# Who makes the low weight parts of an odd head: two of four moved from VectorE to GpSimd

## The chip, the cores and the metric

The kernel runs on one core of a Trainium2 chip. The metric is the device time of one execution in microseconds (us), the lower the better. PE is TensorE, PEld its weight load, DVE is VectorE, ACT is ScalarE, POOL is GpSimd and SP the engine that issues most transfers.

## The reference, cut to what matters

A trunk of two layers over 512 tokens of width 1024, all in float32. Layer 0 (even) mixes by a state-space scan and window attention; layer 1 (odd) by an mLSTM cell with 16 heads of size 128. Each layer then has an expert lookup and a gated embedding. The change lies in the odd mixer alone:

```
proj = h @ w_in                       # q, k, v, o and two gates
qk = silu(causal_dwconv(concat[q, k], conv_w, conv_b))
hc = mlstm_cell(q, k * 128 ** -0.5, v, ig, lf)      # per head, chunked
hc = rmsnorm(hc, head_norm)
return (sigmoid(o) * hc) @ w_out
```

Per head that is four projections of 1024 to 128 (in the kernel's order k, q, v, o), two causal convolutions of four taps, decay weights, scores, weighted values, a norm and an output gate.

## The kernel before

Matmuls need float32 accuracy from the rounded format fp32r, so every 128x1024 block of weights (a *unit*) is split: ScalarE rounds it to a high part (`split_hi`, line 163), and another engine subtracts that from the raw block to get the low part (`split_lo` on VectorE, line 169; `split_lo_pool` on GpSimd, line 176, the same subtraction). A product (`product`, line 191) is then 24 matmuls: 8 tiles times high·high, high·low and low·high. There are two slots for high and low parts, so ScalarE may split unit u once the product of unit u-2 is done, and four slots for raw blocks, which SP refills when the low part of the unit before in the slot is made. The semaphore `w_lo_ready` counts the low parts in the order of the units, and the product waits on that count.

The odd mixer works head by head. Head 0 is done ahead of a loop; the loop, written as one program per engine, runs over heads n = 1 to 15. TensorE's order in one pass is:

```
lin(n, 0); output(n); lin(n, 1); lin(n, 2); turn(n); lin(n, 3); scores(n); values(n)
```

`lin(n, j)` is projection j of head n (j = 0 k, 1 q, 2 v, 3 o); `output(n)`, `turn(n)` finish the head before it (weighted values, and four transposes of its normed rows); `scores(n)` and `values(n)` begin head n's cell. `lin(n, 3)` writes the PSUM bank of `lin(n, 1)`, and so waits until VectorE has read that bank in `conv(n, 1)` (line 2480).

VectorE's `lo(n, j)` makes the low part of the unit *after* projection j: `lo(n, 1)` is that of `lin(n, 2)`, and `lo(n, 3)` that of the next head's `lin(n+1, 0)`. VectorE's order is `lo(n,0)`, `conv(n,0)` (line 2480, then 440 and 442), `lo(n,1)`, `mean(n)` (lines 2495 to 2502, tiny 128x4 steps), `args` (2535), `normed` (2511), `lo(n,2)`, `conv(n,1)`, `taken_v`, `lo(n,3)`, `gate` (2519), `low` (2526, low part of the gated rows), `taken_o` (2543), `weigh` (2550 to 2557). ScalarE's order is `split(n,0)`, `silu(n,0)`, `split(n,1)`, `squares(n)` (2397), a root, `split(n,2)`, `weights` (2418), `silu(n,1)`, `split(n,3)`, `hi(n)` (2406), `sigmoid(n)`; a `split(n, j)` makes the high part that `lo(n, j)` then subtracts. `silu(n,0)` waits for the end of `conv(n,0)`.

GpSimd makes some low parts ahead of the loop; in the loop it only issues one broadcast of a row per head (line 2289), after `args` of the head before.

Of the kernel before, what the change touches and what calls it, by code (L numbers as in the profile page):

```python
# [32 lines left out]
RAW = 4  # L33
# [4 lines left out]
HEADS = 16  # L38
# [193 lines left out]
class Start:  # L232
# [71 lines left out]
    def gpsimd(self, pool):  # L304
        p, g, const = self.p, self.p.nc.gpsimd, self.const
        g.memset(p.ident[:, :], 0.0).then_inc(self.cleared.sem, 1)
        g.memset(p.ones[:, :], 1.0).then_inc(const.sem, 1)
        pool.wait_ge(self.cleared.sem, self.cleared.at(1))
        g.affine_select(out=p.ident[:, :], in_=p.ident[:, :], compare_op=ALU.not_equal,
                        fill=1.0, base=0, pattern=[[-1, P]], channel_multiplier=1).then_inc(const.sem, 1)  # L310
        g.memset(p.incl[:, :], 1.0).then_inc(self.cleared.sem, 1)
        g.memset(p.after[:, :], 1.0).then_inc(self.cleared.sem, 1)
        g.iota(p.iota[:, :], pattern=[[1, P]], base=0, channel_multiplier=0,
               allow_small_or_imprecise_dtypes=True).then_inc(const.sem, 1)
        g.iota(p.token[:, :], pattern=[[0, 1]], base=GT, channel_multiplier=1,
               allow_small_or_imprecise_dtypes=True).then_inc(const.sem, 1)
        pool.wait_ge(self.cleared.sem, self.cleared.at(3))
        g.affine_select(out=p.incl[:, :], in_=p.incl[:, :], compare_op=ALU.is_ge,
                        fill=0.0, base=0, pattern=[[1, T]], channel_multiplier=-1).then_inc(const.sem, 1)
        g.affine_select(out=p.after[:, :], in_=p.after[:, :], compare_op=ALU.is_ge,  # L320
                        fill=0.0, base=-1, pattern=[[-1, P]], channel_multiplier=1).then_inc(const.sem, 1)
# [1866 lines left out]
class OddMixer:  # L2188
# [79 lines left out]
    def gpsimd(self, pool):  # L2268
        p, g = self.p, self.p.nc.gpsimd
        p.split_lo_pool(pool, self.u0 + 1, (self.u0 + 1) % RAW)  # L2270
        pool.wait_ge(self.norm.ss.sem, self.norm.ss.at(DK))
        g.memset(self.r["one"], 1.0)
        g.memset(self.qk[:, :, 0:CONV - 1], 0.0)
        g.memset(self.vb[:, :, :], 1.0)
        p.split_lo_pool(pool, self.u0 + 2, (self.u0 + 2) % RAW)
        g.memset(self.W[:, :, :], 0.0).then_inc(self.cleared.sem, 1)
        for n in range(2, 4):
            p.split_lo_pool(pool, self.u0 + n + 1, (self.u0 + n + 1) % RAW)
        pool.wait_ge(self.cleared.sem, self.cleared.at(1))
        pool.wait_ge(self.gin.sem, self.gin.at(3))  # L2280
        g.tensor_scalar(self.rsel[:, :], self.negG[:, :], p.ident[0:HEADS, 0:1], None, ALU.mult
                        ).then_inc(self.se.sem, 1)
        pool.dma_start(self.held, self.negG[:, :]).then_inc(self.kept.sem, 16)
        p.split_lo_pool(pool, self.u0 + 5, (self.u0 + 5) % RAW)
        pool.wait_ge(self.kept.sem, self.kept.at(16))
        for n in range(1, HEADS):
            if n > 1:
                pool.wait_ge(self.ag.sem, self.ag.at(4 * n))
            pool.dma_start(self.row[:, :], self.held[n:n + 1, :].to_broadcast([P, T])).then_inc(self.bc.sem, 16)
        pool.wait_ge(self.se.sem, self.se.at(1))  # L2290
        pool.wait_ge(self.added.sem, self.added.at(1))
        self.after.pool_sums(pool)
# [175 lines left out]
    def vector(self, dve):  # L2468
        p, v, h0, o0, W, r, sm = self.p, self.p.nc.vector, self.h0, self.o0, self.W, self.r, self.sm
# [2 lines left out]
        negG, cols, qk, tmp, rstd = self.negG, self.cols, self.qk, self.tmp, self.norm.rstd  # L2472

        def lo(n, j):
            p.split_lo(dve, n * 4 + h0 + j + 1, (h0 + j + 1) % RAW)

        def conv(n, j):

            dve.wait_ge(used.sem, n * 4 + h0 + j + 1)
            v.tensor_tensor(qk[:, j, CONV - 1:], p.ps[:, j, :], rstd, ALU.mult).then_inc(self.taken.sem, 1)  # L2480
            dve.wait_ge(self.taken.sem, n * 3 + self.taken.base + j + 1)
            if j:
                dve.wait_ge(self.si.sem, n * 2 + self.si.base + j)
            tile = n + (HEADS if j == 0 else 0)
            conv_steps(p.nc, link, qk[:, j, :], [tmp[:, k % 2, :] for k in range(CONV)],
                       [p.par[:, bass.ds(tile * CONV + COLS["od_conv_w"] + k, 1)] for k in range(CONV)],
                       p.par[:, bass.ds(tile + COLS["od_conv_b"], 1)]).then_inc(self.cv.sem, 1)

        def mean(n):

            dve.wait_ge(self.nu.sem, n + self.nu.base)
            dve.wait_ge(self.sq.sem, n * 4 + self.sq.base)
            den = p.ps[:, 2:4, 0:260].rearrange("p b (j e) -> p b j e", e=130)[:, :, :, P]
            s4 = [sm[:, k, :] for k in range(5)]
            link(v.tensor_copy(s4[1].rearrange("p (b j) -> p b j", b=2), den))
            link(v.scalar_tensor_tensor(out=s4[2], in0=s4[1], scalar=-1.0, in1=s4[1], op0=ALU.mult, op1=ALU.max))
            link(v.tensor_tensor(s4[2], s4[2], self.emc[:, :], ALU.max))
            link(v.reciprocal(s4[1], s4[2]))
            link(v.scalar_tensor_tensor(out=s4[2], in0=s4[0], scalar=1.0 / P, in1=s4[1], op0=ALU.mult,
                                        op1=ALU.mult))  # L2500
            link(v.tensor_tensor(s4[2], s4[2], s4[1], ALU.mult))
            v.tensor_scalar(s4[3], s4[2], EPS, None, ALU.add).then_inc(self.ms.sem, 1)

        def normed(n):

            s4 = [sm[:, k, :] for k in range(5)]
            dve.wait_ge(self.ro.sem, n + self.ro.base)
            link(v.reciprocal(s4[4], s4[3]))
            link(v.tensor_tensor(s4[4], s4[4], s4[1], ALU.mult))
            num = p.ps[:, 2:4, 0:260].rearrange("p b (j e) -> p b j e", e=130)[:, :, :, 0:P]  # L2510
            v.tensor_tensor(self.hnb[:, :, :].rearrange("p (b j) e -> p b j e", b=2), num,
                            s4[4].rearrange("p (b j) -> p b j", b=2).unsqueeze(3).to_broadcast([P, 2, 2, P]),
                            ALU.mult).then_inc(self.hn.sem, 1)
# [9 lines left out]
        def low(n, half, slot):  # L2523
            dve.wait_ge(self.yh.sem, n + self.yh.base)
            y = self.y(half)
            v.tensor_tensor(y[1][:, slot, :], self.yf[:, :], y[0][:, slot, :].bitcast(F32), ALU.subtract
                            ).then_inc(self.yl.sem, 1)

        def taken_v(n):
            dve.wait_ge(used.sem, n * 4 + h0 + 3)  # L2530
            v.tensor_tensor(self.vT[:, :], p.ps[:, 0, :], rstd, ALU.mult).then_inc(self.taken.sem, 1)

        def args(n, spread):
            for s in range(TT):
                v.tensor_scalar(W[:, s, s * P:], spread[:, s * P:], cols[:, 0, s, bass.ds(n, 1)], 0.0,
                                ALU.add, ALU.min).then_inc(self.ag.sem, 1)

        def floors(n):
            v.tensor_copy(self.emc[:, :], cols[:, 1, :, bass.ds(n, 1)].rearrange("p j o -> p (j o)"))
# [59 lines left out]
        def body(n, half, i):  # L2599
            link.enter(i, self.STEP)  # L2600
            lo(n, 0)
            conv(n, 0)
            lo(n, 1)
            mean(n)
            dve.wait_ge(self.bc.sem, n * 16 + self.bc.base)
            args(n, self.row[:, :])
            normed(n)
            floors(n)
            lo(n, 2)
            conv(n, 1)  # L2610
            taken_v(n)
            lo(n, 3)
            gate(n)
            low(n, half, i)
            taken_o(n)
            weigh(n)
            link.leave(HEADS // 2 - half)
        self.loops(dve, body)

        def ahead(k):  # L2620
            p.split_lo(dve, o0 + k + 1, (o0 + k + 1) % RAW)

        def evict(k):
            half, q = OUT_UNITS[k]
            if half == 1:
                dve.wait_ge(used.sem, o0 + k + 1)
                v.tensor_tensor(p.x[:, q, :], p.ps[:, self.OUT_BANK[q], :], p.x[:, q, :], ALU.add
                                ).then_inc(self.added.sem, 1)
        ahead(0)
        mean(HEADS)  # L2630
        normed(HEADS)
# [155 lines left out]
```

## Time and profile before

| what | us |
|---|---|
| median of 3 timed runs | 3873.95 (3873.43 to 3877.39) |
| the profiled execution, its own time | 3893.15 |
| its span | 3891.5 |
| one head in the loop (2077.75 to 2105.17) | 27.42 |

The profiled execution is 19.2 us (0.5%) longer than the median of the timed runs, and 1.65 us longer than its span. Start times in the views count from the start of the span. An instruction's own line is the line number behind its engine's name; where a helper records it, that is the helper's line.

### The profile page before, as it was taken

What the parts mean: (1) busy time and instruction counts of PE and PEld (TensorE: products, weight loads), DVE (VectorE), ACT (ScalarE), POOL (GpSimd) and SP (SyncE); (2) the same over time, 40 slices, a digit from 0 to 9 for tenths busy, and PEclk for the clock granted to TensorE, in tenths of its full rate; (3) what the DMA queues carried; (4) which work ended last, traced back from release to release, by engine and by line L of the source; (5) the groups of instructions that cost most, each with busy time, mean ns of one, the idle gap of its engine ahead of it and who ended that gap; (6) DMA issues with size and microseconds to landing.
All of it is one profiled execution on the core that took longest, in us unless ns stands there. A gap on an engine that the chain in (4) does not pass through costs nothing.

```text
span 3891.5 us, 60334 instructions
## 1 busy us (share of the span) xinstructions
PE 3833.1 (98%) x18945; PEld 3308.9 (85%) x18945; DVE 2804.0 (72%) x5198; ACT 1878.9 (48%) x3594; POOL 1667.1 (43%) x1769
## 2 busy tenths in 40 slices
PE   9998999999999999999999999999999999999998
PEld 7665888888888999999788888888888888999997
DVE  4647799778742688887777774998777724778876
ACT  3747433577743333335555553333777733333334
POOL 0311335778720566651200001436877702556641
PEclk9999999999999999999999999999999999999999
DMA  9547466555556899994588873334555656999972
GB/s 275 170 150 191 163 208 202 196 197 187 192 211 203 295 359 362 356 352 145 173 237 236 241 211 114 106 122 154 204 187 191 223 198 215 344 339 360 363 279 92
DMA packets 547288, 875.95 MB, mean 225 GB/s; under 512 B 40593, under 2 KB 384785, under 8 KB 543281
## 3 DMA queue, kind: packets, MB, share of 16 engines
q1 hardware_dynamic: 458688, 605.81, 47.8%
q0 software_dynamic: 51568, 201.04, 14.0%
q10 hardware_dynamic: 36864, 67.13, 4.6%
q8 instruction: 75, 1.23, 0.1%
q14 instruction: 93, 0.75, 0.1%
HBM read 745.57 MB, written 262.21 MB: 259 GB/s over the span
## 4 chain that ended last, share of the span: by engine, by line
PE 86%; issue 5%; DVE 4%; ACT 3%; POOL 1%; another core or an unknown queue 0%; DMA 0%; ACTq 0%; DVEq 0%; SPq 0%; POOLq 0%
PE ps L191 77%; PE ps L1768 2%; ACT first_scaled L1787 1%; DVE own_sum L1636 1%; POOL w_lo L176 1%; PE ps L2332 1%; PE ps L2311 1%; ACT w_hi L163 1%; PE ps L1269 1%; PE ps L2082 1%; DVE w_lo L169 1%; PE ps L614 0%; PE ps L615 0%; PE ps L600 0%; DVE gate_group L1697 0%
## 5 line engine op out<-in xcount | busy, mean ns | idle before, releaser
L163 ACT ACTIVATE w_hi<-w_raw 128x1024 fp32r<-128x1024 f32 x692 | 732.3, 1059 | 1209.7 <-PE ps L191 891.8
L169 DVE TENSOR_TENSOR w_lo<-w_raw,w_hi 128x1024 fp32r<-128x1024 f32 x583 | 717.2, 1230 | 670.2 <-ACT w_hi L163 539.9
L191 PE MATMUL ps<-h_hi,w_hi 128*128 128x512 f32 (+1 forms) x3072 | 1155.9, 376 | 18.2 <-DVE w_lo L169 7.9
L191 PE MATMUL ps<-h_hi,w_lo 128*128 128x512 f32 (+1 forms) x3072 | 1143.3, 372 | 0.0
L191 PE MATMUL ps<-h_lo,w_hi 128*128 128x512 f32 (+1 forms) x3072 | 1142.0, 372 | 0.0
L191 PE MATMUL ps<-y_hi,w_hi 128*128 128x512 f32 (+1 forms) x2368 | 871.4, 368 | 8.2 <-DVE w_lo L169 6.4
L191 PE MATMUL ps<-y_hi,w_lo 128*128 128x512 f32 (+1 forms) x2368 | 867.9, 367 | 0.0
L191 PE MATMUL ps<-y_lo,w_hi 128*128 128x512 f32 (+1 forms) x2368 | 867.3, 366 | 0.0
L191 PEld LDWEIGHTS ps<-h_hi,w_hi 128*128 128x128 f32 x3072 | 577.9, 188 | 110.6 <-issue 13.2
L191 PEld LDWEIGHTS ps<-h_hi,w_lo 128*128 128x128 f32 x3072 | 577.7, 188 | 82.2
L191 PEld LDWEIGHTS ps<-h_lo,w_hi 128*128 128x128 f32 x3072 | 578.1, 188 | 78.5 <-issue 2.2
L1749 POOL TENSOR_SCALAR second_hot<-iota,token_keys 128x128 fp32r<-128x128 f32 x768 | 540.6, 718 | 0.0
L191 PEld LDWEIGHTS ps<-y_hi,w_hi 128*128 128x128 f32 x2368 | 446.0, 188 | 63.7 <-DVE w_lo L169 8.9
L191 PEld LDWEIGHTS ps<-y_hi,w_lo 128*128 128x128 f32 x2368 | 445.3, 188 | 53.6
L191 PEld LDWEIGHTS ps<-y_lo,w_hi 128*128 128x128 f32 x2368 | 445.8, 188 | 50.8
L1607 POOL DMA_INDIRECT own_act<-acts,own_act_at x256 | 296.3, 1157 | 417.1 <-DMA acts<-gelu 339.7
L1617 POOL DMA_INDIRECT own_rows<-value_rows,own_row_at x256 | 317.5, 1240 | 298.2 <-DVE own_sum L1636 235.6
L176 POOL TENSOR_TENSOR w_lo<-w_raw,w_hi 128x1024 fp32r<-128x1024 f32 x109 | 284.6, 2611 | 313.1 <-ACT w_hi L163 313.1
L1787 ACT ACTIVATE first_scaled<-first_hot,token_keys 128x128 fp32r<-128x128 f32 x1344 | 404.5, 387 | 0.3 <-DVE first_scaled L1719 0.2
L1636 DVE SCALAR_TENSOR_TENSOR own_sum<-own_rows,own_act,own_sum 128x1024 f32<-128x1024 f32 x254 | 325.3, 1281 | 3.9 <-DVE own_sum L1636 0.5
L1190 ACT ACTIVATE gelu<-ps 128x512 f32<-128x512 f32 x256 | 150.9, 589 | 294.3 <-PE ps L191 293.7
L1718 DVE TENSOR_SCALAR first_hot<-iota,token_keys 128x128 f32<-128x128 f32 x768 | 182.8, 306 | 70.0 <-PE ps L1768 37.9
(376 smaller groups left out, 3555.4 us busy)
## 6 DMA issues: line engine op xcount, KB each, us to landing
value_rows<-in_v SPq DMA_DIRECT2D x256, 512.0 KB, 5.9
w_raw<-in_u SPq DMA_DIRECT2D x256, 512.0 KB
w_raw<-in_v SPq DMA_DIRECT2D x256, 512.0 KB
acts<-gelu ACTq DMA_DIRECT2D x256, 256.0 KB, 2.2
gates<-gate_group POOLq DMA_DIRECT2D x28, 2048.0 KB, 8.0
blocks<-acts SPq DMA_DIRECT2D x256, 192.0 KB
blocks<-gates SPq DMA_DIRECT2D x96, 512.0 KB
w_raw<-in_od_in SPq DMA_DIRECT2D x65, 512.0 KB
```

The lines of the kernel that those rows point to most:

```text
L163: self.nc.scalar.activation(self.wh[:, slot % SPL, :], self.raw[:, slot, :], ACT.Copy).then_inc(self.sig("w_hi_ready").sem, 1)
L169: self.nc.vector.tensor_tensor(self.wl[:, slot % SPL, :], self.raw[:, slot, :], self.wh[:, slot % SPL, :].bitcast(F32), ALU.subtract).then ...
L176: self.nc.gpsimd.tensor_tensor(self.wl[:, slot % SPL, :], self.raw[:, slot, :], self.wh[:, slot % SPL, :].bitcast(F32), ALU.subtract).then ...
L191: ins = self.nc.tensor.matmul(out, a[:, s, w], b[:, k, :], start=first and j == 0 and m == 0, stop=last and j == n - 1 and m == 2)
L1190: p.nc.scalar.activation(self.ga[:, s, :], p.ps[:, s, :], ACT.Gelu).then_inc(self.ge.sem, 1)
L1607: pool.indirect_dma_start(self.act[:, k:k + 1], None, self.acts, bass.IndirectOffsetOnAxis(ap=self.act_at[:, k:k + 1], axis=0)).then_inc(s ...
L1617: pool.indirect_dma_start(self.ring[:, r, :], None, self.rows.rows, bass.IndirectOffsetOnAxis(ap=self.row_at[:, k:k + 1], axis=0)).then_in ...
L1636: ins = v.scalar_tensor_tensor(out=total, in0=self.ring[:, r, :], scalar=self.act[:, k:k + 1], in1=total, op0=ALU.mult, op1=ALU.add)
L1718: ins = v.tensor_scalar(o1[:, t % R1, :], p.iota[:, :], self.key(0, t), None, ALU.is_equal)
L1749: ins = p.nc.gpsimd.tensor_scalar(self.o2[:, t % self.R, :], p.iota[:, :], self.key(1, t), None, ALU.is_equal)
L1768: ins = p.nc.tensor.matmul(self.bank(q)[:, r, :, :].rearrange("p c a -> p (c a)"), self.o2[:, t, :], self.os[:, t, :, :].rearrange("p c a ...
L1787: ins = p.nc.scalar.activation(self.os[:, t % self.R, c, :], self.o1[:, t % self.R1, :], ACT.Copy, scale=self.key(2 + c, t))
```

## The change

In the loop, GpSimd makes the low parts `lo(n, 1)` and `lo(n, 3)`; VectorE keeps `lo(n, 0)` and `lo(n, 2)`. As the count of `w_lo_ready` must rise in the order of the units, each engine now first waits until the low part before its own is there (both count on one semaphore). VectorE waits so once more behind the loop, ahead of the output weights. GpSimd's new subtractions stand behind the row broadcast in its program: row n, `low(n-1, 3)`, `low(n, 1)`, and one `low(15, 3)` at the end: 30 in all.

```diff
@@ OddMixer.gpsimd
         pool.wait_ge(self.kept.sem, self.kept.at(16))
+
+        def low(n, j):
+            u = n * 4 + self.h0 + j + 1
+            pool.wait_ge(p.sig("w_lo_ready").sem, u)
+            p.split_lo_pool(pool, u, u % RAW)
+
         for n in range(1, HEADS):
             if n > 1:
                 pool.wait_ge(self.ag.sem, self.ag.at(4 * n))
             pool.dma_start(self.row[:, :], self.held[n:n + 1, :].to_broadcast([P, T])).then_inc(self.bc.sem, 16)
+            if n > 1:
+                low(n - 1, 3)
+            low(n, 1)
+        low(HEADS - 1, 3)
@@ OddMixer.vector
         def lo(n, j):
+            dve.wait_ge(p.sig("w_lo_ready").sem, n * 4 + h0 + j + 1)
             p.split_lo(dve, n * 4 + h0 + j + 1, (h0 + j + 1) % RAW)
...
             lo(n, 0)
             conv(n, 0)
-            lo(n, 1)
             mean(n)
...
             taken_v(n)
-            lo(n, 3)
             gate(n)
...
+        dve.wait_ge(p.sig("w_lo_ready").sem, o0 + 1)
         ahead(0)
```

## Rows read from the trace of the kernel before

**Rows 1.** The page's busy times by engine: us, share of the span, instructions

```profile
PE 3833.1 (98%) x18945; PEld 3308.9 (85%) x18945; DVE 2804.0 (72%) x5198; ACT 1878.9 (48%) x3594; POOL 1667.1 (43%) x1769
```

**Rows 2.** Busy times in the window of one head: length, engines, clock, transfers

```profile
2077.75:2105.17 27.42, 27.42 (x134) 22.48 (x133) 20.96 (x43) 15.84 (x27) 0.54 (x1) 1.00 0.81 239
```

**Rows 3.** Chain of waits in that head: start us, length us, what

```profile
2077.75 5.50 PE ps L191 x24
...
2085.49 10.94 PE ps L191 x48
...
2096.87 5.71 PE ps L191 x24
```

**Rows 4.** Timeline of PE in that head: start, length, instruction

```profile
2082.86 0.40 PE L191 MATMUL ps<-h_hi,w_lo 128*128 128x512 f32 x1
...
2090.82 0.39 PE L191 MATMUL ps<-h_hi,w_hi 128*128 128x512 f32 x1
...
2096.04 0.40 PE L191 MATMUL ps<-h_hi,w_lo 128*128 128x512 f32 x1
2096.27 0.60 PE L2319 MATMUL ps<-ident,head_out 128*128 128x128 f32 x4
2096.84 0.49 PE L191 MATMUL ps<-h_hi,w_hi 128*128 128x512 f32 x1
...
2104.57 0.60 PE L2339 MATMUL ps<-ident,od_vT 128*128 128x128 f32 x4
2104.93 0.48 PE L191 MATMUL ps<-h_hi,w_hi 128*128 128x512 f32 x1
```

**Rows 5.** Timeline of DVE in that head; in brackets idle time and releaser

```profile
2082.31 1.22 DVE L169 TENSOR_TENSOR w_lo<-w_raw,w_hi 128x1024 fp32r<-128x1024 f32 x1
2083.44 0.68 DVE L2480 TENSOR_TENSOR qk_rows<-ps,rstd 128x512 f32<-128x512 f32 x1
...
2089.31 1.23 DVE L169 TENSOR_TENSOR w_lo<-w_raw,w_hi 128x1024 fp32r<-128x1024 f32 x1 [1.65 <-ACT w_hi L163]
2090.83 0.16 DVE L2495 COPY od_small<-ps 128x4 f32<-128x4 f32 x1 [0.30 <-ACT od_sqj L2397]
2091.03 0.16 DVE L2496 SCALAR_TENSOR_TENSOR od_small<-od_small 128x4 f32<-128x4 f32 x1
...
2096.03 0.68 DVE L2480 TENSOR_TENSOR qk_rows<-ps,rstd 128x512 f32<-128x512 f32 x1
...
2101.91 1.23 DVE L169 TENSOR_TENSOR w_lo<-w_raw,w_hi 128x1024 fp32r<-128x1024 f32 x1 [1.05 <-ACT w_hi L163]
...
2104.75 0.69 DVE L2526 TENSOR_TENSOR od_y_first<-od_yf,od_y_first 128x512 f32 x1 [0.95 <-ACT od_y_first L2406]
```

**Rows 6.** Timeline of ACT in that head: the splits behind the two silu

```profile
2088.23 1.04 ACT L163 ACTIVATE w_hi<-w_raw 128x1024 fp32r<-128x1024 f32 x1
...
2100.83 1.05 ACT L163 ACTIVATE w_hi<-w_raw 128x1024 fp32r<-128x1024 f32 x1
```

**Rows 7.** GpSimd's subtraction in all stages: ns, least/median/most, first and last start

```profile
L176 POOL TENSOR_TENSOR w_lo<-w_raw,w_hi x109: 2333/2405/4498, 425.0 to 2714.6; 128x1024 fp32r<-128x1024 f32 x109
```

**Rows 8.** Timelines of ACT, POOL and DVE where low parts meet VectorE's work

```profile
2636.10 1.06 ACT L163 ACTIVATE w_hi<-w_raw 128x1024 fp32r<-128x1024 f32 x1 [3.37 <-PE ps L191]
...
2637.24 4.50 POOL L176 TENSOR_TENSOR w_lo<-w_raw,w_hi 128x1024 fp32r<-128x1024 f32 x1 [2.03 <-ACT w_hi L163]
...
2637.20 2.29 DVE L1540 TENSOR_TENSOR pos_equal<-pos_float,iota 128x2048 f32<-128x2048 f32 x1
2639.53 4.36 DVE L1543 TENSOR_TENSOR pos_equal<-pos_equal,key_index 128x2048 f32<-128x2048 f32 x1
```

**Rows 9.** Timelines of POOL and PE where a product waits for GpSimd

```profile
2432.31 2.53 POOL L176 TENSOR_TENSOR w_lo<-w_raw,w_hi 128x1024 fp32r<-128x1024 f32 x1 [4.31 <-ACT w_hi L163]
...
2434.90 0.50 PE L191 MATMUL ps<-h_hi,w_hi 128*128 128x512 f32 x1 [0.72 <-POOL w_lo L176]
...
2440.24 0.39 PE L191 MATMUL ps<-h_hi,w_lo 128*128 128x512 f32 x1
```

## The prediction

> **What bounds the kernel now.** I read the page's busy times first [rows 1]: TensorE is busy for 98% of the span, VectorE for 72%, GpSimd for 43%. That is a mean over stages, so next comes the window of one head of the odd loop [rows 2], the only stage that the change touches. There TensorE is busy for all of 27.42 us at the full clock (granted 1.00, the 2.4 GHz level), VectorE for 20.96 us, and GpSimd for 0.54 us: on the face of it a full engine, a half idle one, and an idle one. The chain of waits [rows 3] agrees: from end to end of the head it names TensorE alone.
>
> The last matmuls show that this is not quite so. Busy TensorE hides short waits, because the modelled ends of matmuls overlap the next ones. The group of four transposes behind `scores` starts at 2104.57 and the product behind it 0.36 us later; the same group in `turn` starts at 2096.27 and its product, `lin(n,3)`, 0.57 us later [rows 4]. So `lin(n,3)` stands for 0.21 us, which is also the 5.71 against 5.50 us in the chain [rows 3]. It waits for VectorE to read its bank: that read starts at 2096.03 [rows 5] and the product 0.81 us later. VectorE and ScalarE go round in a loop of their own, `conv(n,0)`, `silu`, split, `squares`, `mean`, root, `lo(n,2)`, `conv(n,1)`, `silu`, split, `lo(n,3)`, `gate`, `weigh`, `lo(n+1,0)`, `conv(n+1,0)`, and its last step is back to back: `lo(n,0)` from 2082.31 for 1.22 us, `conv(n,0)` at 2083.44, though the product it reads ended at 2082.86 + 0.40 = 2083.26 [rows 4, 5]. That loop sets 27.42 us; TensorE alone would go round in 27.42 - 0.21 = 27.21 us. The two are nearly balanced, and the most that any relief of VectorE can give is 0.21 us x 15 heads = 3.2 us.
>
> **What the change adds: `lo(n,1)`.** This low part feeds `lin(n,2)`, and its high part can't come early: `silu(n,0)` needs `conv(n,0)`, which needs `lin(n,0)`. From the start of `conv(n,0)` at 2083.44 to the end of that split (2088.23 + 1.04 = 2089.27) it is 5.83 us [rows 5, 6]. On VectorE the low part then ran from 2089.31 for 1.23 us, to 2090.54, and `lin(n,2)` began at 2090.82 [rows 4, 5]: 0.28 us in hand. GpSimd's same subtraction of the same shape takes 2.333 us at least and 2.405 us in the median of 109 [rows 7]. I take 2.40 us, since GpSimd reaches it while VectorE is idle (below).
>
> Hops: from the end of a split to GpSimd 2637.24 - 2637.16 = 0.08 us [rows 8]; from GpSimd to the product 2434.90 - 2434.84 = 0.06 us [rows 9]; from a product to VectorE no row here shows one that is bare, so between 0 and the 0.18 us at `conv(n,0)` above; I take 0.06, as the nearest.
>
> The end of `lin(n,0)` to the first matmul of `lin(n,2)` is, for TensorE, 2090.82 - 2083.26 = 7.56 us of other work (`output`, `lin(n,1)`). By the new way it is 0.06 + 5.83 + 0.08 + 2.40 + 0.06 = 8.43 us. `lin(n,2)` starts 0.87 us late.
>
> A product that restarts after a stand is also longer: after such a wait its first matmul starts at 2434.90 and the last ends at 2440.24 + 0.39 = 2440.63, 5.73 us [rows 9], against 2090.82 to 2096.44, 5.62 us, now [rows 4]: 0.11 us more. Against it, `lin(n,3)` now comes later than VectorE's read of its bank, and its 0.21 us go. Per head: 0.87 + 0.11 - 0.21 = 0.77 us. TensorE can't make this up, as `conv(n+1,0)` waits for `lin(n+1,0)`, so the delay comes again in each of 15 heads: **11.5 us**.
>
> **What the change removes and moves on VectorE.** `lo(n,1)` filled a hole: VectorE was idle before it for 1.65 us and after it until ScalarE's squares let `mean` start at 2090.83 [rows 5]. Removing it gives nothing. Removing `lo(n,3)` (1.23 us) takes a step out of VectorE's loop. But both of GpSimd's subtractions can hold VectorE up. Where the two meet in the trace [rows 8], a subtraction that starts at 2637.24, just behind a VectorE operation on two SBUF operands (2637.20, 2.29 us), takes 4.50 us, and VectorE's next such operation takes 4.36 instead of 2.29 us: one stands until the other is done. The Trainium skill's page "SBUF — State Buffer" (section "Who interferes with whom") states this as a lock that whoever starts first holds for the whole instruction. By that, `mean`'s second step, which has two SBUF operands, would wait from 2091.03 to GpSimd's end at 2089.27 + 0.08 + 2.40 = 2091.75: 0.72 us. Everything behind moves by it: `lin(n,3)` would now come at 2096.84 + 0.77 = 2097.61, with its bank read at 2096.84 + 0.72 = 2097.56 just in time (`lo(n,2)` is earlier still), and the split for `lo(n,3)` ends at 2101.88 + 0.72 = 2102.60 [rows 5, 6]. GpSimd makes `lo(n,3)` to 2105.08. `low`, again with two SBUF operands, stands until then instead of starting at 2104.75 [rows 5], so VectorE's loop is 0.33 us longer than now, 27.75 us, in place of shorter by up to 1.23 us. That is below the new 27.42 + 0.77 = 28.19 us, so it doesn't enter the sum: VectorE's freed time is given back in the lock or spent waiting for TensorE.
>
> `lo(n,3)` itself, ready at 2105.08 against the old start of `lin(n+1,0)` at 2104.93, which is now about 0.8 us later, stays hidden with 0.6 us in hand; without the delay by `lo(n,1)` it would cost some 0.2 us.
>
> **Waits and queues.** VectorE's new wait ahead of `lo(n,2)` is for 2091.75, long past; the one ahead of `lo(n+1,0)` is for 2105.08, and `taken_o` and `weigh` come before it. Behind each stand the two convolutions; neither is held. GpSimd's row broadcast stood behind `args` alone; it now also follows `low(n,1)`, which ends before `args` of that head, so it goes out as before. SP's refill of a raw slot is let go 1.2 and 1.9 us later. The slot is needed a head later: 2091.75 to 2088.23 + 27.42 = 2115.65 leaves 23.9 us, which I count as cover. The loop's end and the output projection wait on the same things as now and move as a whole.
>
> **The sum.** The profiled execution takes 3893.15 us; with 11.5 us it would be 3904.7. The timed median lies 19.2 us lower for causes that the profile doesn't show; I carry the difference over: 3873.95 + 11.5 = 3885.5 us, 0.30% slower. Bounds of this case: a subtraction of 2.333 us and no restart cost give 0.77 - 0.07 - 0.11 = 0.59 us per head, 8.9 us; keeping the 0.21 us wait at `lin(n,3)` gives 0.98 us, 14.7 us. So 3882.8 to 3888.7. Differences under 0.2% (7.75 us, or 0.52 us per head) can hardly be told from none by a measurement of this kernel.
>
> **Rivals.**
> 1. *It is hidden, or VectorE's relief pays.* If GpSimd's part comes in time, the cover is TensorE's 7.56 us, and the gain at most the 3.2 us above: 3870.8 to 3874, not slower. For it: TensorE's share is full only by modelled ends, and VectorE's loop does lead now. Against: the part must take at most 7.56 - 6.03 = 1.53 us, and no GpSimd row is under 2.333. The Trainium skill's page "Perfetto Trace Analysis" (section "Identifying the Most-Contended Engine") holds matmul busy time for no good measure and looks at weight loads instead. By that estimate TensorE would have 27.42 - 22.48 = 4.94 us of room per head; the even pace of the products in rows 3 speaks against it.
> 2. *It costs, but less than can be told*: the low part under 2.15 us in effect, or steps between `conv(n,0)` and the split shorter in timed runs than under the profiler by 0.25 us of the 5.83. 0 to 7.7 us: 3874 to 3881.7. For it speaks the 19.2 us that profiling adds somewhere.
> 3. *The lock decides*: GpSimd's part queues behind a VectorE operation and takes 4.50 us [rows 8], 2.1 us more, in every head: 11.5 + 31.5 = 43 us, 3917; behind one of `mean`'s 0.16 us steps it is 0.16 us more, 13.9 us. Against the large one: from the end of `conv(n,0)` to 2090.83 VectorE has nothing left to start.
>
> **How the numbers follow.** My forecast 0.70, rival 1 0.06 (its 3.2 us are under the bound, so it counts as the same; half of it I give to a gain for a reason that I don't see), rival 2 0.14, rival 3 in a form above 3889 0.10. The range takes in the forecast's own 3882.8 to 3888.7, reaches down over most of rival 2 and up over its mild neighbour: 3877.5 to 3892. So slower 0.80, the same 0.17, faster 0.03.
>
> **What would show it.** After: a head of 28.2 us; 15 waits of TensorE for GpSimd's low part, each some 0.9 us, all at `lin(n,2)`; 139 subtractions on GpSimd and 553 on VectorE; those in the loop at 2.4 us; `mean`'s second step held for about 0.7 us; `lin(n,3)` down to 5.5 us in the chain. I am wrong if the wait is at `lin(n,0)`, if the head stays under 27.9 us, or if GpSimd's parts in the loop run at 2.8 us or more.

## The result, and the profile after

The changed kernel takes 3888.71 us in the median of 7 runs (3887.26 to 3890.22), the kernel before 3873.95 us (3872.11 to 3877.39, 7 runs): 1.0037 of before, 95% interval 1.0027 to 1.0046, so 10.5 to 17.8 us slower. Forecast were 3885.5 us and 11.5 us more.

The profiled execution of before was 19 us above its median, that of the changed kernel (3890.22 us) 1.5 us above, so the two spans can't be compared. The odd loop can: from the first to the last matmul of `output`. Source view of that line in the kernel before, and then in the changed kernel (count, ns least/median/most, first and last start):

```profile
L2311 PE MATMUL ps<-v_turned_od,od_w x320: 272/275/277, 1918.6 to 2332.1; 128*128 128x130 f32 x160
```

```profile
L2321 PE MATMUL ps<-v_turned_od,od_w x320: 272/275/277, 1916.3 to 2342.3; 128*128 128x130 f32 x160
```

413.5 us have become 426.0: 12.5 us of the 14.8 lie in the loop. Some 13 of the 19 us lie behind it: from the start of this last matmul to the end of the span it was 1559.4 us in the kernel before (3891.5 - 2332.1) and 1546.3 us in the changed one (3888.6 - 2342.3). The changed kernel's window of one head (its length, then the busy time of TensorE, weight load, VectorE, ScalarE and GpSimd) and its chain of waits there, against [rows 2, 3]:

```profile
2051.89:2080.12 28.23, 27.50 (x136) 22.37 (x133) 20.92 (x41) 15.74 (x26) 5.29 (x3) 1.00 0.80 232
```

```profile
2052.13 5.52 PE ps L191 x24
...
2063.66 2.38 POOL w_lo L176
...
2066.09 5.77 PE ps L191 x24
...
2072.29 5.47 PE ps L191 x24
...
2080.36 5.51 PE ps L191 x24
```

A head takes 28.23 us in place of 27.42. TensorE is no longer busy all through it (27.50 us), and GpSimd's 2.38 us stand in the chain ahead of one product, the third. The product behind the transposes, 5.71 us in [rows 3], is down to 5.47. The view of waits over the loop (us in all, times, longest) shows that it is so in every head:

```profile
PEld ps L191 <- POOL w_lo L176: 17.6, 15, 1.4
PE ps L191 <- POOL w_lo L176: 11.3, 15, 1.0
DVE qk_rows L2491 <- PE ps L191: 9.8, 15, 1.8
```

VectorE, freed of two subtractions, now waits for TensorE 15 times at `conv(n,0)`, where in [rows 5] it ran back to back. The steps of the head in the timeline of the changed kernel, TensorE first (answering to [rows 4]):

```profile
2057.23 0.40 PE L191 MATMUL ps<-h_hi,w_lo 128*128 128x512 f32 x1
...
2066.09 0.50 PE L191 MATMUL ps<-h_hi,w_hi 128*128 128x512 f32 x1 [0.73 <-POOL w_lo L176]
...
2071.46 0.40 PE L191 MATMUL ps<-h_hi,w_lo 128*128 128x512 f32 x1
2071.70 0.60 PE L2329 MATMUL ps<-ident,head_out 128*128 128x128 f32 x4
2072.05 0.47 PE L191 MATMUL ps<-h_hi,w_hi 128*128 128x512 f32 x1
```

and ScalarE, GpSimd and VectorE (answering to [rows 5, 6]):

```profile
2062.47 1.04 ACT L163 ACTIVATE w_hi<-w_raw 128x1024 fp32r<-128x1024 f32 x1
...
2063.66 2.37 POOL L176 TENSOR_TENSOR w_lo<-w_raw,w_hi 128x1024 fp32r<-128x1024 f32 x1 [12.64 <-ACT w_hi L163]
...
2076.90 2.36 POOL L176 TENSOR_TENSOR w_lo<-w_raw,w_hi 128x1024 fp32r<-128x1024 f32 x1 [7.65 <-ACT w_hi L163]
...
2057.67 0.69 DVE L2491 TENSOR_TENSOR qk_rows<-ps,rstd 128x512 f32<-128x512 f32 x1 [0.58 <-PE ps L191]
...
2065.06 0.16 DVE L2506 COPY od_small<-ps 128x4 f32<-128x4 f32 x1 [3.17 <-ACT od_sqj L2407]
2065.26 0.80 DVE L2507 SCALAR_TENSOR_TENSOR od_small<-od_small 128x4 f32<-128x4 f32 x1
...
2077.45 2.36 DVE L2537 TENSOR_TENSOR od_y_first<-od_yf,od_y_first 128x512 f32 x1 [1.06 <-ACT od_y_first L2416]
```

VectorE's `lo(n,0)`, the step ahead of `conv(n,0)`:

```profile
2055.87 1.22 DVE L169 TENSOR_TENSOR w_lo<-w_raw,w_hi 128x1024 fp32r<-128x1024 f32 x1
```

The reader sees both of GpSimd's subtractions, 2.37 and 2.36 us, and beside each a VectorE operation that should be short: `mean`'s second step takes 0.80 us instead of 0.16 and ends where the first subtraction ends (2066.03); `low` takes 2.36 us instead of 0.69, and the second subtraction ended at 2079.26.

### The profile page after: what moved, and what is told of

The parts are those of the page before. It is cut to its first block, busy times and chain, and to the rows that moved or that the text cites. A ratio compares the mean times of both kernels' runs of the same rounds, so it can differ in the third digit from the quotient of the medians.

```text
span 3888.6 us, 60350 instructions
## 1 busy us (share of the span) xinstructions
PE 3832.7 (99%) x18945; PEld 3306.5 (85%) x18945; DVE 2806.7 (72%) x5168; ACT 1877.4 (48%) x3594; POOL 1732.1 (45%) x1799
## 4 chain that ended last, share of the span: by engine, by line
PE 87%; DVE 4%; ACT 3%; issue 3%; POOL 2%; DMA 0%; ACTq 0%; DVEq 0%; SPq 0%; POOLq 0%
PE ps L191 80%; PE ps L1768 2%; POOL w_lo L176 2%; ACT first_scaled L1787 1%; DVE od_tmp L442 1%; PE ps L2342 1%; ACT w_hi L163 1%; PE ps L1269 1%; PE ps L2082 1%; PE ps L614 0%; PE ps L615 0%; PE ps L600 0%; DVE gate_group L1697 0%; DVE qk_rows L2491 0%; DVE ssd_weights L1121 0%
## 5 line engine op out<-in xcount | busy, mean ns | idle before, releaser
L169 DVE TENSOR_TENSOR w_lo<-w_raw,w_hi 128x1024 fp32r<-128x1024 f32 x553 | 680.9, 1231 | 607.7 <-ACT w_hi L163 594.5
L176 POOL TENSOR_TENSOR w_lo<-w_raw,w_hi 128x1024 fp32r<-128x1024 f32 x139 | 355.4, 2557 | 623.9 <-ACT w_hi L163 623.9
```

Source lines behind the costliest of these rows:

```text
L169: self.nc.vector.tensor_tensor(self.wl[:, slot % SPL, :], self.raw[:, slot, :], self.wh[:, slot % SPL, :].bitcast(F32), ALU.subtract).then ...
L176: self.nc.gpsimd.tensor_tensor(self.wl[:, slot % SPL, :], self.raw[:, slot, :], self.wh[:, slot % SPL, :].bitcast(F32), ALU.subtract).then ...
```

## The experiments

Each experiment was timed beside the kernel before on the same chip (e1 to e4 on one, e5 and e6 on a second, e7 on a third), so times are compared by the ratio. The head is the time from one start of a product to the start of the same product a head later, in the middle of the loop; the loop is the stretch used above.

| run | what it is | median, us | before, us | ratio, 95% interval | head | loop |
|---|---|---|---|---|---|---|
| before | | | 3873.95 | 1 | 27.42 | 413.5 |
| changed | `lo(n,1)`, `lo(n,3)` on GpSimd | 3888.71 | 3873.95 | 1.0037 (1.0027 to 1.0046) | 28.23 | 426.0 |
| e1 | only `lo(n,3)` | 3875.35 | 3875.21 | 1.0001 (0.9992 to 1.0010) | 27.28 | 412.5 |
| e2 | only `lo(n,1)` | 3889.38 | 3875.21 | 1.0035 (1.0021 to 1.0048) | 28.22 | 425.5 |
| e3 | changed, `lo(n,1)` of half width | 3874.24 | 3875.21 | 0.9995 (0.9986 to 1.0004) | 27.30 | 411.7 |
| e4 | only `lo(n,0)` | 3885.48 | 3875.21 | 1.0028 (1.0018 to 1.0038) | 28.03 | 422.3 |
| e5 | changed, earlier split | 3887.93 | 3875.06 | 1.0031 (1.0020 to 1.0043) | 28.22 | 425.9 |
| e6 | before, earlier split | 3870.47 | 3875.06 | 0.9988 (0.9979 to 0.9997) | 27.19 | 410.0 |
| e7 | e6 with `lo(n,3)` on GpSimd | 3871.75 | 3874.01 | 0.9994 (0.9985 to 1.0003) | 27.19 | 410.1 |

**e1 and e2: each half alone.**

```diff
 # e1, against the changed kernel: GpSimd
             if n > 1:
                 low(n - 1, 3)
-            low(n, 1)
 # VectorE
             conv(n, 0)
+            lo(n, 1)
             mean(n)
```

```diff
 # e2, against the changed kernel: GpSimd
-            if n > 1:
-                low(n - 1, 3)
             low(n, 1)
-        low(HEADS - 1, 3)
 # VectorE
             taken_v(n)
+            lo(n, 3)
             gate(n)
```

> Only lo(n,3) goes to GpSimd; VectorE makes lo(n,1) again. My theory: the whole cost is the longer lo(n,1), and lo(n,3) is hidden. Then TensorE no longer waits for GpSimd, VectorE's loop is shorter by some 0.4 us (low starts when GpSimd ends, about 0.4 us before its old time), TensorE's own 27.2 to 27.3 us per head lead, and the time is 1 to 3 us below before. Rival, that the lock on VectorE or the new waits cost the time: a part of the 14.8 us, 3 us or more, stays here.

> Only lo(n,1) goes to GpSimd; VectorE makes lo(n,3) again. My theory: all of the cost is here, a head of 28.2 us as in the changed kernel, 11 to 15 us above before; VectorE's loop with mean held by 0.64 us would be 28.06 us, just under it. Rival, that lo(n,3) and the hold of low behind it carry the cost: a head under 27.7 us, less than 4 us above before.

e1 can't be told from before; its head is 27.28 us, and no wait of TensorE for GpSimd is left in the loop. Two starts of `lin(n,0)` in its chain, and then GpSimd and VectorE in its timeline:

```profile
2049.33 5.50 PE ps L191 x24
...
2076.62 5.50 PE ps L191 x24
```

```profile
2073.47 2.35 POOL L176 TENSOR_TENSOR w_lo<-w_raw,w_hi 128x1024 fp32r<-128x1024 f32 x1 [7.67 <-ACT w_hi L163]
...
2074.03 2.34 DVE L2536 TENSOR_TENSOR od_y_first<-od_yf,od_y_first 128x512 f32 x1 [1.06 <-ACT od_y_first L2415]
```

`low` is held here too, 2.34 us, and it costs nothing that can be seen. The expected gain of 1 to 3 us shows in the loop (1.0 us) and not in the time (0.1 us above before), where it would be too small to tell. e2 has the whole loss: a head of 28.22 us. Its waits over the loop and its chain:

```profile
PEld ps L191 <- POOL w_lo L176: 17.4, 15, 1.2
```

```profile
2063.68 2.39 POOL w_lo L176
2066.11 5.75 PE ps L191 x24
```

So the loss is `lo(n,1)` alone, and neither `lo(n,3)` nor the hold of `low` carries a part that can be seen. e2 doesn't tell the late low part from the hold of `mean` beside it (its second step takes 0.80 us here too), for here they come out nearly equal. VectorE's `lo(n,0)` and `conv(n,0)`:

```profile
2056.41 1.21 DVE L169 TENSOR_TENSOR w_lo<-w_raw,w_hi 128x1024 fp32r<-128x1024 f32 x1
2057.69 0.69 DVE L2488 TENSOR_TENSOR qk_rows<-ps,rstd 128x512 f32<-128x512 f32 x1
```

From start to start that is 1.28 us, against 1.13 us in [rows 5], so VectorE's own loop, with `mean` held, is only some 0.15 us shorter than the head. In the changed kernel, which has `lo(n,3)` off VectorE, the same gap is 1.80 us.

**e3: the same hand-over, half the length.**

```diff
+            if j == 3:
+                p.split_lo_pool(pool, u, u % RAW)
+                return
...
+            g.tensor_tensor(p.wl[:, u % SPL, 0:UNIT // 2], p.raw[:, u % RAW, 0:UNIT // 2],
+                            p.wh[:, u % SPL, 0:UNIT // 2].bitcast(F32),
+                            ALU.subtract).then_inc(p.sig("w_lo_ready").sem, 1)
```

> The changed kernel, but GpSimd's lo(n,1) covers only the first half of the unit's columns (the other half of the low part is left as the unit two before had it); all waits and the order are those of the changed kernel. My theory, that the length of the subtraction sets the cost: it takes about 1.25 us, is ready 0.2 us before lin(n,2) wants it, the waits of TensorE for GpSimd go, mean isn't held, and the time is 1 to 3 us below before. Rival, that the hand-over to another engine (waits, order, hops) costs: it stays 4 us or more above before.

GpSimd subtracts the first half of the columns; the low part of the other half is left out. The half takes 1.29 us. GpSimd's and VectorE's rows:

```profile
2057.52 1.29 POOL L2294 TENSOR_TENSOR w_lo<-w_raw,w_hi 128x512 fp32r<-128x512 f32 x1 [12.34 <-ACT w_hi L163]
...
2058.93 0.16 DVE L2512 COPY od_small<-ps 128x4 f32<-128x4 f32 x1 [3.17 <-ACT od_sqj L2413]
2059.12 0.16 DVE L2513 SCALAR_TENSOR_TENSOR od_small<-od_small 128x4 f32<-128x4 f32 x1
```

It ends at 2058.81, before `mean`'s second step, which takes 0.16 us again, and the loss is gone, with every wait and the order of the changed kernel in place. Of the expected gain the loop shows 1.8 us, the time 1.0 us with an interval that takes in none. It is the length that costs, and not the hand-over. That the limit is about 1.5 us is worked out; no run has a length between 1.29 and 2.37 us. The shorter subtraction takes away both the late low part and the hold of `mean`, so this run doesn't tell the two apart either.

**e4: another low part, to see the hold by itself.**

```diff
 # against the changed kernel: GpSimd
-            if n > 1:
-                low(n - 1, 3)
-            low(n, 1)
-        low(HEADS - 1, 3)
+            low(n, 0)
 # VectorE: lo(n, 1) and lo(n, 3) again, lo(n, 0) no more
```

> GpSimd makes only lo(n,0), the low part with 2.5 us in hand on paper; VectorE makes the other three. It tells whether GpSimd's subtraction holds VectorE. With the hold: the mask steps of weigh (two SBUF operands) stand until GpSimd ends, some 1.9 us, output(n) and conv(n,0) come 0.7 to 0.9 us late in each head, a head of about 28.1 us, 8 to 13 us above before. Without a hold VectorE only loses a step of 1.13 us, TensorE leads with 27.2 to 27.3 us, and the time is 1 to 3 us below before.

```profile
2050.94 2.39 POOL L176 TENSOR_TENSOR w_lo<-w_raw,w_hi 128x1024 fp32r<-128x1024 f32 x1 [13.42 <-ACT w_hi L163]
...
2051.46 2.62 DVE L2561 TENSOR_TENSOR od_w<-od_w,incl 128x128 f32<-128x128 f32 x4
...
2054.74 1.50 PE L2318 MATMUL ps<-v_turned_od,od_w 128*128 128x130 f32 x11 [0.57 <-DVE v_turned_od L2565]
```

The four masks of `weigh` take 2.62 us: they stand until GpSimd ends at 2053.33. In the kernel before they took 0.90 us together:

```profile
2080.89 0.90 DVE L2553 TENSOR_TENSOR od_w<-od_w,incl 128x128 f32<-128x128 f32 x4
```

`output(n)` then waits for VectorE. The head is 28.03 us, though VectorE has one step less, and TensorE never waits for this low part in the loop. So the hold by itself costs time here, as expected.

**e5: the low part made early.** ScalarE rounds the block before the `silu`, as soon as the first product is done.

```diff
             split(n, 0)
-            silu(n, 0)
             split(n, 1)
+            silu(n, 0)
             squares(n)
```

> The changed kernel with ScalarE's split(n,1) ahead of silu(n,0), so that GpSimd can make lo(n,1) as soon as lin(n,0) is done, some 3 us before lin(n,2) wants it. My theory: the waits of TensorE for GpSimd at lin(n,2) go, but GpSimd now runs beside conv(n,0), whose steps have two SBUF operands and stand for some 2 us; mean comes 1.2 us late, VectorE's loop takes 28.0 to 28.3 us, and the time stays 8 to 14 us above before: the cost only moves. Rival, that the late lo(n,1) alone is the cost and a hold of VectorE has cover: 3 us or less above before.

```profile
2058.11 2.55 POOL L176 TENSOR_TENSOR w_lo<-w_raw,w_hi 128x1024 fp32r<-128x1024 f32 x1 [7.54 <-ACT w_hi L163]
...
2058.58 2.63 DVE L442 SCALAR_TENSOR_TENSOR od_tmp<-qk_rows,params,od_tmp 128x512 f32<-128x512 f32 x1 [0.16 <-DVE od_tmp L440]
...
2065.24 0.16 DVE L2506 COPY od_small<-ps 128x4 f32<-128x4 f32 x1 [2.23 <-ACT od_sqj L2407]
...
2071.25 0.50 PE L191 MATMUL ps<-h_hi,w_hi 128*128 128x512 f32 x1 [0.77 <-DVE qk_rows L2491]
```

```profile
PE ps L191 <- DVE qk_rows L2491: 11.0, 14, 0.9
```

TensorE's waits for GpSimd are gone, but one step of the convolution takes 2.63 us, where in the kernel before it took 0.75:

```profile
2085.11 0.75 DVE L442 SCALAR_TENSOR_TENSOR od_tmp<-qk_rows,params,od_tmp 128x512 f32<-128x512 f32 x1 [0.16 <-DVE od_tmp L440]
```

TensorE now waits for VectorE's read of its bank, at `lin(n,3)`, 0.77 us here and 0.9 us at most in a head. The head is 28.22 us, as in the changed kernel.

**e6 and e7: the same swap without the change, and with its harmless half.** e6 is the kernel before with e5's edit; e7 adds e1's `lo(n,3)`.

> The kernel before with the same swap on ScalarE; VectorE makes all low parts. It tells whether VectorE's and ScalarE's loop led the kernel before by 0.21 us per head. My theory: squares and mean come 0.9 us earlier, lin(n,3) no longer waits for VectorE's read of its bank, TensorE's own pace of 27.2 us per head is what is left, and the time is 2 to 4 us below before. Rival, that TensorE was bound by itself at 27.42 us: no change of the head.

> The kernel before with ScalarE's split(n,1) ahead of silu(n,0), and of the change only its lo(n,3) on GpSimd. My theory: TensorE alone leads with 27.19 us per head already without the change, so relieving VectorE of lo(n,3) adds nothing: the head stays at 27.19 us and the time 2 to 5 us below before, the same as with the swap alone. Rival, that VectorE's relief is worth something once the low part is not late: a head under 27.1 us, 7 us or more below before.

e6's timeline of TensorE around the transposes, and its chain:

```profile
2060.21 0.60 PE L2319 MATMUL ps<-ident,head_out 128*128 128x128 f32 x4
2060.57 0.47 PE L191 MATMUL ps<-h_hi,w_hi 128*128 128x512 f32 x1
```

```profile
2041.69 5.50 PE ps L191 x24
...
2068.88 5.50 PE ps L191 x24
...
2096.07 5.50 PE ps L191 x24
```

The product follows the transposes by 0.36 us where it was 0.57 in [rows 4], and a head takes 27.19 us. The time is 4.6 us below before (2 to 4 us were expected), with an interval, 0.03 to 0.21%, that just excludes none: the one version whose interval lies below the kernel before. Two starts of `lin(n,0)` in e7's chain:

```profile
2046.02 5.50 PE ps L191 x24
...
2073.21 5.50 PE ps L191 x24
```

The head is 27.19 us in e7 too: GpSimd's help adds nothing there, and by the ratio its time lies between e6 and before. e5 is e7 with `lo(n,1)` on GpSimd and differs from it in nothing else: 28.22 against 27.19 us, so with the earlier split that one low part costs 1.03 us per head. As TensorE doesn't wait for GpSimd there, that is the hold.

## Why the prediction was right

The forecast was slower by 11.5 us, for the reason that the runs then showed. Point by point:

- *`lo(n,1)` on GpSimd is late for `lin(n,2)`.* Shown by e2 (all of the loss), e1 (none) and e3 (gone at half the length). Forecast 0.87 us late: in the changed kernel the third product starts at 2066.09, 8.46 us behind the end of `lin(n,0)` at 2057.63, against 7.56 us, so 0.90. The view's 15 waits are 0.75 us in the mean, where some 0.9 was forecast; they count from the end of the matmul before, which the profile models. That the late low part leads in the changed kernel, and not the hold of `mean`, is read from VectorE: from `lo(n,0)` at 2055.87 to `conv(n,0)` at 2057.67 it is 1.80 us against 1.13 us in [rows 5], so VectorE's own loop has 0.67 us in hand. By this estimate it takes 28.23 - 0.67 = 27.56 us (27.75 forecast), and with the low part in time 0.14 of the 0.81 us would be left.
- *The restart.* 2066.09 to 2071.86 is 5.77 us against 5.62: 0.15, forecast 0.11.
- *The wait at `lin(n,3)` goes.* 2072.05 - 2071.70 = 0.35 us instead of 0.57: 0.22, forecast 0.21. The sum is 0.90 + 0.15 - 0.22 = 0.83 us, and the head grew by 0.81; forecast 0.77.
- *The size.* The loop grew by 12.5 us, the time by 14.8 (10.5 to 17.8), against 11.5. Of the terms the hop from ScalarE to GpSimd was the one too small: 2063.66 - 2063.51 = 0.15 us, not 0.08; the subtraction was 2.37 us, not 2.40. The rest of 2.3 us outside the loop was not located, and is inside the interval; the stretch ahead of the loop alone differs by 7.5 us between the profiled executions of this case (the first matmul of `output` starts at 1911.1 us in e6 and at 1918.6 before). The measured 3888.71 us lies at the upper end of the forecast's bounds, 3888.7, which stood for a wait at `lin(n,3)` that did go.
- *`mean` and `low` held, hidden behind the rest.* `mean`'s step was held for 0.64 us (0.72 forecast), `low` for 1.67 us. VectorE still waited 0.58 us for TensorE at `conv(n,0)`. e4 and e5 show that the hold is real and costs 0.6 to 0.8 us per head against the kernel before where nothing covers it (1.03 us for e5 against e7). The Trainium skill's page "SBUF — State Buffer" (section "Who interferes with whom") calls the ports that VectorE and GpSimd share an exclusive lock, kept by whoever comes first for the whole instruction. These traces agree: `mean`'s step on 128x4 elements stood until GpSimd was done (0.80 us instead of 0.16).
- *VectorE and TensorE nearly balanced, 0.21 us apart.* e6 shows it: with that wait gone a head takes 27.19 us, where 27.21 was worked out. This also speaks against rival 1: with the wait gone and with VectorE relieved as well (e7) no run found more room on TensorE than these 0.2 us a head, let alone 4.94. Rivals 2 and 3 didn't come about: the loss could be told, and the subtractions in the loop took 2.37 us at most.
- *`lo(n,3)` hidden.* It was. The 0.2 us that it was to cost without the delay by `lo(n,1)` did not show: in e1, where `mean` is not held either, GpSimd ends it at 2075.82 and the product begins at 2076.62.

e5 says something that the prediction didn't: with the low part early the loss stays, so "late" was one of two prices for the same 2.4 us. In both orders that were run, `lo(n,1)` on GpSimd costs. That it must cost in any order isn't shown: in e5 VectorE has nothing to do for 2.23 us between `conv(n,0)` and `mean(n)`, not much less than the subtraction takes, and no run has GpSimd wait for the end of `conv(n,0)` with the high part already made.

## What to carry to other kernels

Before an operation moves to a slower engine, take the time from when its input is ready to when its output is wanted, hops included, and compare that with the slower engine's duration; here about 1.5 us, worked out, stood against 2.4, while the busy shares (72% and 43%) suggested room. Then look at what the other engine does at that moment: here a VectorE step with two SBUF operands stood until GpSimd's subtraction was done, while `mean`'s first step, which reads PSUM, kept its 0.16 us beside the same subtraction. And a TensorE that is busy for 100% may still wait: compare the same pair of instructions in two places, and look for the order on the engine that it waits for (e6: a swap of two lines gained what the move of 30 subtractions did not).

## What the runs showed that was not expected

From the end of ScalarE's split to the start of GpSimd's subtraction it was 0.15 us in the changed kernel, where the forecast took 0.08 us from another stage [rows 8]. It is so in all of the loop: 29 of its 30 subtractions on GpSimd start 0.15 or 0.16 us behind their split (one 0.47 us), and 102 in other stages of the same trace 0.07 or 0.08 us. Those in the loop have one wait more ahead of them; whether that is the cause no run tests.
